# Moving the gate and shift blocks of the modulation one to three projections later in a diffusion-transformer layer

### What is the reference?

```python
def modulation(cond, w_mod, b_mod):
    m = jax.nn.silu(cond) @ w_mod + b_mod          # (1, 2048) @ (2048, 6*2048)
    return jnp.split(m, 6, axis=-1)
...
# for each of the two token groups:
sh1, sc1, ga1, sh2, sc2, ga2 = modulation(...)     # v = 0, 1, 2, 3, 4, 5 in the kernel
h = rms_norm(x, g_attn_pre) * (1 + sc1) + sh1
qa, ka, va, qb, kb, vb = project(h, w_in)          # 8 + 8 + 8 + 8 + 2 + 2 heads of 128
oa = neighbourhood_attention(qa, ka, va, ...)      # group A (latent tokens)
ob = attend(rope(rms(qb)), rope(rms(kb)) and cached keys, vb and cached values)
o = concat(oa, ob) @ w_out
x = x + ga1 * rms_norm(o, g_attn_post)
h = rms_norm(x, g_ffn_pre) * (1 + sc2) + sh2
x = x + ga2 * rms_norm(conv_ffn(h, w_up, conv_w, conv_b, w_down), g_ffn_post)
```

### What does the change do?

The three blocks of kvB move to later passes, and so do those behind them: qB0 now takes (2, 0), qB1 two blocks, kA1 two, vA1 three and qA1 four. In the order of loads, the weights of qB0 come directly behind those of kvB, and the later ones stand so that each block still precedes its use. All twelve blocks use s1.

```diff
-MODS = {"qA0": (), "kA0": (), "vA0": (), "kvB": ((2, 0), (2, 1), (2, 2)), "qB0": ((2, 3),), "qB1": ((3, 0),),
-        "kA1": ((3, 1), (3, 2)), "vA1": ((3, 3), (4, 0), (4, 1)), "qA1": ((4, 2), (4, 3))}
+MODS = {"qA0": (), "kA0": (), "vA0": (), "kvB": (), "qB0": ((2, 0),), "qB1": ((2, 1), (2, 2)),
+        "kA1": ((2, 3), (3, 0)), "vA1": ((3, 1), (3, 2), (3, 3)), "qA1": ((4, 0), (4, 1), (4, 2), (4, 3))}
...
-             ("c", 0, 2, E_AT), ("c", 0, 3, s2), ("vA0", WX_AT), ("kvB", s2), (2, 0), (2, 1), ("qB0", s0), (2, 2), ("qB1", s2), (2, 3),
-             ("kA1", s0), (3, 0), ("vA1", s2), (3, 1), (3, 2), ("qA1", s0), (3, 3), (4, 0), (4, 1), (4, 2), (4, 3)]
+             ("c", 0, 2, E_AT), ("c", 0, 3, s2), ("vA0", WX_AT), ("kvB", s2), ("qB0", s0), (2, 0), ("qB1", s2), (2, 1), (2, 2),
+             ("kA1", s0), (2, 3), (3, 0), ("vA1", s2), (3, 1), (3, 2), ("qA1", s0), (3, 3), (4, 0), (4, 1), (4, 2), (4, 3)]
...
-                    p.w_add("m%d_%d" % e, "mod", e, 16, WX_AT if e == (2, 1) else s1)
+                    p.w_add("m%d_%d" % e, "mod", e, 16, s1)
```

### Where does the old version spend its time?

One profiled execution on the slowest core, in us unless ns is written; L12 is line 12 of the kernel. 1 busy time (PEld: TensorE's weight loads), 2 busy tenths in 40 slices (PEclk: granted clock), 3 DMA queues, 4 the chain that ended last, 5 costly groups with the idle time before them and its releaser, 6 DMA issues.

```text
span 3132.8 us, 40076 instructions; the slowest of 8 cores (3123.7 to 3132.8 us)
## 1 busy us (share of the span) xinstructions
PE 2921.3 (93%) x15020; PEld 1372.7 (44%) x15020; DVE 1307.5 (42%) x1822; ACT 1027.4 (33%) x1787; POOL 290.7 (9%) x317
## 2 busy tenths in 40 slices
PE   3768899989999999999998998989999999999997
PEld 2324533444444444444444444544444444444443
DVE  2125733555541343443344445245540343442445
ACT  3035766544322220220225246644322220220223
POOL 0012500000100000001000000000000001001001
PEclk9779999999999999999999999999999999999999
DMA  9989565595948749948937897494946737747548
GB/s 199 149 122 155 82 91 81 89 178 151 120 54 118 86 55 108 91 62 111 109 53 172 145 171 105 88 166 138 125 58 89 93 53 91 81 58 92 74 68 127
DMA packets 362707, 333.64 MB, mean 106 GB/s; under 512 B 43478, under 2 KB 343302, under 8 KB 354582
## 3 DMA queue, kind: packets, MB, share of 16 engines
q0 software_dynamic: 331536, 263.48, 64.5%
q1 hardware_dynamic: 30982, 67.60, 6.9%
HBM read 533.68 MB, written 44.07 MB: 184 GB/s over the span
## 4 chain that ended last, share of the span: by engine, by line
PE 83%; DMA 6%; ACT 3%; DVE 3%; issue 2%; POOL 1%; SPq 1%; another core or an unknown queue 1%; DVEq 0%; ACTq 0%; POOLq 0%
PE PS L1205 39%; PE PS L1219 18%; PE PS L1179 7%; PE PS L1038 7%; PE PS L1035 4%; DMA M<-w_mod 3%; PE PS L1147 1%; PE PS L947 1%; PE PS L1164 1%; PE PS L1166 1%; DMA M<-xs 1%; DMA M<-w_in 1%; DMA M<-w_up 1%; SPq L1999 1%
## 5 line engine op out<-in xcount | busy, mean ns | idle before, releaser
L1205 PE MATMUL PS<-M 128*128 128x512 bf16 x5632 | 1221.5, 380 | 13.3 <-ACT M L1435 5.6
L1205 PEld LDWEIGHTS PS<-M 128*128 128x128 bf16 x5632 | 551.6, 98 | 681.0 <-issue 20.8
L1219 PE MATMUL PS<-M 128*128 128x512 bf16 x2816 | 613.8, 380 | 0.0
L1800 DVE SCALAR_TENSOR_TENSOR M<-PS,taps,M 128x1023 f32<-128x1023 f32 (+1 forms) x176 | 225.5, 1281 | 773.6 <-ACT M L1446 773.6
L1446 ACT ACTIVATE M<-PS,taps 128x1024 f32<-128x1024 f32 x176 | 211.7, 1204 | 940.1 <-PE PS L1205 940.1
L1219 PEld LDWEIGHTS PS<-M 128*128 128x128 bf16 x2816 | 275.3, 98 | 333.4 <-issue 6.1
L1038 PE MATMUL PS<-M 128*128 128x512 bf16 x1536 | 362.5, 385 | 9.7 <-DMA M<-w_in 8.9
L1803 DVE SCALAR_TENSOR_TENSOR M<-PS,taps,M 128x1023 f32<-128x1023 f32 (+1 forms) x176 | 225.5, 1281 | 18.7 <-DVE M L1800 0.5
L1179 PE MATMUL PS<-M 128*128 128x512 bf16 x1024 | 227.0, 383 | 1.6 <-ACT M L1393 0.8
L1038 PEld LDWEIGHTS PS<-M 128*128 128x128 bf16 x1536 | 149.0, 99 | 172.8 <-issue 23.1
L1820 DVE TENSOR_TENSOR M<-PS,M 128x512 f32<-128x512 f32 x192 | 127.0, 687 | 234.0 <-PE PS L1219 234.0
(11 more groups left out here) (181 smaller groups left out, 2147.1 us busy)
## 6 DMA issues: line engine op xcount, KB each, us to landing
M<-w_up POOLq DMA_DIRECT2D x80, 1024.0 KB, 17.7
M<-w_mod POOLq DMA_DIRECT2D x24, 2048.0 KB, 30.2
M<-w_down POOLq DMA_DIRECT2D x32, 1408.0 KB, 12.8
M<-w_in POOLq DMA_DIRECT2D x18, 2048.0 KB, 22.6
M<-xs SPq DMA_DIRECT2D x16, 1024.0 KB, 13.4
M<-w_out POOLq DMA_DIRECT2D x8, 2048.0 KB, 24.7
M<-xp SPq DMA_DIRECT2D x16, 1024.0 KB, 8.2
ys<-M SPq DMA_DIRECT2D x8, 1024.0 KB, 6.0
```

The source lines that it names most:

```text
L1205: m = e.matmul(out=bank(pb + tb), lhsT=W[:, c, hf * 256 + ci * 128:hf * 256 + (ci + 1) * 128], rhs=hT[:, c, tb * 512:(tb + 1) * 512], star ...
L1219: m = e.matmul(out=bank(b), lhsT=gT[:, k, t * 128:(t + 1) * 128], rhs=W[:, k, :], start=k == 0, stop=k == 10)
L1800: e.scalar_tensor_tensor(out=a3[:, :, 1:ln], in0=p3[:, :, 0:ln - 1], scalar=taps[:, 0, ch:ch + 1], in1=a3[:, :, 1:ln], op0=ALU.mult, op1=A ...
```

### How fast was the old version?

| what | value |
|---|---|
| time, median of 3 runs | 3130.84 us (3130.3 to 3139.36) |
| profiled execution: its time / its span on the slowest core | 3134.34 us / 3132.8 us |
| spans of the 8 cores | 3123.7 to 3132.8 us |
| granted TensorE clock, mean of a core | 0.974 to 0.977 |
| busy: PE, DVE, ACT, POOL | 93%, 42%, 33%, 9% |
| DMA queue of GpSimd (q0), share of 16 engines | 64.5%, 263.48 MB |
| chain of work that ended last | PE 83%, DMA 6%, ACT 3%, DVE 3% |

### What happened to the run time?

The edit cost 0.95% of the run time.

The changed kernel is slower: 1.0095 times the time of the kernel before, 95% interval 1.0056 to 1.0135, which is 30 us more (18 to 42). Several executions ran disturbed and are left out; the two that count took 3157.96 and 3166.92 us, against 3129.6 to 3139.36 in four of the kernel before. The forecast was 3155 us, 3139 to 3169.

What follows compares the result with a forecast made beforehand. TensorE runs in fixed order and is nearly always busy, so weights that land late were taken to cost the time. Early projections -6, last projection +21 and output weights +9 gave +24 us: 3155 us, range 3139 to 3169.

Steps and rivals of the forecast that it cites:

- The gain of 6 us in the early projections: TensorE's waits for blocks behind the group B keys and the third of the group A values vanish: -6.0 us.
- The last projection, +21 us: Four blocks through one slot, each load begun after the previous block's use: four times 17.8, 71 us instead of 50.5.
- The first block is worst: In the last projection, its load starts as the projection does, and two tiles to cover it need only 6.92 us.
- slow restart: In the last projection, slow restarts of TensorE hide inside the load periods of about 17.8 us; no time added.
- The output weights, +9 us: At the last projection's end a whole load, 15 us, is left in the queue instead of about 6: +9 us.
- The price of a block's load: A gate or shift block's load alone takes at least 16.2 us; in a queue, about 15 us per 2 MB.
- the 24 us: Whole kernel: the sum -6 + 21 + 9 = +24 us, giving 3155 us.
- The named way to the other side: Lone block needs 12 to 13 us, only the first stalls, output weights keep slack: 3133 us; faster 0.03, same 0.10.

### Why was the prediction right?

The change costs time (1.0095, interval 1.0056 to 1.0135, about 30 us) because it puts four blocks of 2 MB into the last input projection, all through one slot. Each load there begins only when the block before it is used, so that projection takes 69.1 us instead of 50.5, as the median of the cores (8 of these 18.6 us go with the second place below; the rest is TensorE's own work and stops there). And a whole output-weight load is still in the queue at its end, behind which the last output weights come so late that the output projection stops for 8.9 to 12.8 us. With only the use of blocks (4, 0) and (4, 1) moved there, and nothing else changed (the late half of the change), the kernel was slower by 26 us (1.0083). With the blocks of the group B keys moved on as in the change, and the last two projections left as they were (the early half), it was faster by 6 us (0.998). With a second place for every other block of the last projection the whole change cost 5 us (1.0017). So the cause is shown: made alone it costs nearly the whole, left out it costs nothing, and with a second place most of it is gone.

Point by point:

- **The gain of 6 us in the early projections** was forecast from two waits for blocks that would vanish. The early half alone gave 0.998, 6 us, and there the stretch to the end of the group A values was 5.7 us shorter: 4.0 us of waits (median of the cores before), and matmuls that had run slower behind a wait. In the kernel before, eight matmuls behind the wait for the fourth block of the vector sh2 (v = 3) took 3.53 us, the next eight of that projection 1.73. With the whole change the stretch shrank by 9.7 us; two blocks that left it are worth about 2 more, and about 2 were not traced.
- **The last projection, +21 us,** was forecast as a chain of four times 17.8 us, 71 us. The profiled core showed 19.6, 17.7, 16.5 and 19.4 us from issue to issue, 73.1 in all, and the median core 69.1: +18.6 us. The chain held from the second block on, with 16.5 us in the median; the first period, 18.9 to 20.1 us on the eight cores, was not the load's but TensorE's own, as the next point shows. That four times 17.8 came so near is in part luck.
- **"The first block is worst", one step inside that sum, was wrong.** TensorE did not wait for it at all; its three waits, 10.2 us on the profiled core, were for the second to the fourth block. Three things cover the first load. The last block of sh2 (v = 3) now falls at the very end of the values, and TensorE's transposes of that vector take a PSUM bank that the next projection needs; VectorE copies it out only behind a reciprocal of 3.37 us, so TensorE stood 3.8 us. Then its first 32 matmuls took 9.47 us instead of 7.07, so this slow restart did not hide inside a load, as the forecast had it. Last, a first unit of attention scores stands ahead of the block in TensorE's order and waits 1.81 us for ScalarE, as it did before, too. The block began 591.91 - 573.90 = 18.0 us after the issue of its load.

  TensorE's timeline after shows all of it in two lines, and below them stand 20 us by engine, first before, then after (stretch, us, PE, PEld, DVE, ACT, POOL busy, granted clock, DMA share, GB/s; before, the last projection begins only 5.8 us into this stretch):

```profile
578.79 9.47 PE L1035 MATMUL PS<-M 128*128 128x512 bf16 x32 [3.79 <-DVE modcols L1638]
...
591.91 1.05 PE L1013 MATMUL PS<-M,scT 128*32 128x512 bf16 x16
```

```profile
575.00:595.00 20.00, 17.58 (x106) 7.95 (x104) 11.33 (x14) 6.44 (x11) 0.74 (x1) 1.00 0.58 94
```

```profile
575.00:595.00 20.00, 14.39 (x75) 6.14 (x75) 9.48 (x13) 1.87 (x4) 0.74 (x1) 0.83 0.61 106
```

  The granted clock was 1.00 of full speed before and 0.83 after, in a stretch that holds those 3.8 us of idleness; 0.83 is a mean of two levels. Where TensorE stood idle for all of 704 to 712 us, waiting for output weights, it was 0.50. The Trainium skill, "TensorE: Matmul & The Clock Gate", section "What's actually happening", says that the clock has two levels, 1.2 and 2.4 GHz, and that the lower one is what an idle engine falls to; the trace agrees with its 0.50 and 1.00.
- **So the last projection has two limits, and the prediction saw only one.** With a second place for the blocks it took 60.7 us without any wait for a block, not 50.5. The 10 us between are TensorE's own: two more blocks (2 us), the 3.8 us behind VectorE, 2.9 us of slower matmuls there (9.96 instead of 7.07 for the first 32), and about 1.5 that was not traced further. By the trace some 7 of these 10 hang on where the last block of sh2 falls; no run moved that block alone. The one slot costs the remaining 8 us of that stage, and another 8 (169.7 against 161.7) in the next, since the output weights start later.
- **The output weights, +9 us,** were sized as a whole load of 15 us left in the queue at the end of the last projection, where 6 were left before and the last output load came just in time. The wait was 8.9 to 12.8 us, and without the first output load it was zero on every core, with the stage back at 156.4 us (156.6 before). So that load brings the wait about, as forecast, but the size has another make-up. 11.2 us of queue were left instead of 3.2 (medians), and before, the last load had been there 3 to 7 us ahead of its use. What the forecast did not have is SyncE's queue: as the output projection begins, SyncE issues two loads of 1 MB (`xs`). Before, they met the last output load in its final 1 to 5 us; after, they ran beside most of it. First before, then after, SyncE's issue and the time to landing of the last three output loads, issued 1.15 us apart:

```profile
674.28 1.48 SPq L2020 DMA_DIRECT2D M<-xs  x2
DMA to landing us min/median/max: 18.8/30.4/44.1
```

```profile
690.49 0.99 SPq L2020 DMA_DIRECT2D M<-xs  x2
DMA to landing us min/median/max: 24.8/37.7/63.8
```

  So the last load landed 14.9 us behind the one ahead of it before, and 27.3 us after; on the eight cores 13.9 to 14.9 and 23.7 to 27.3. In all six profiled kernels the cores with such a late last load (22.6 us or more) are those that waited, and the others had 12.8 to 17.2 us and waited for 0.5 us at most. At the earlier pace (14.3 us, median) the wait would have been 1 to 3 us: an estimate from these landings, since no run leaves the `xs` loads out. That +9 met the wait is therefore partly luck. The stage grew by 13.1 us in the median: beside the wait, matmuls ran slower around it (9.77 us for the first 32 on the profiled core, 7.07 where the clock was full).
- **The price of a block's load,** taken as 16.2 us or more, was that of the slowest core before: on the other seven the quickest block load landed in 12.5 to 14.7 us. After, the quickest took 12.5 to 14.0 us on the eight cores, with a median of 17.6 on the profiled one. The Trainium skill, "HBM Reference", section "Specifications (TRN2)", gives a core about 358 GB/s when both cores of a pair stream, and "DMA: Bandwidth & Descriptors", section "Anatomy of one DMA", a fixed 2.0 us; with 4 MB read as float32 that makes an estimate of 13.7 us. The four loads of the last projection after landed in 12.5 to 17.6 us, on both sides of it; the trace decides.
- **What the sum left out:** everything behind the output projection was 8.6 us shorter after (medians), and 4.7 to 5.2 us shorter with the late half alone, with two places and without the first output load. The stretch up to the end of the context tokens' projections and the end behind the last matmul shrank by about 3 and 4 us. No run here isolates the cause. The terms that were forecast came to 22 us in the medians (-9.7 + 18.6 + 13.1), against 24, and to 33 on the slowest core, which sets the time; there 8.9 come off again behind the output projection. So the 24 us fit the sum of the stages well, and that they fit the total, too, owes something to luck.

The named way to the other side, that a lone block needs only 12 to 13 us between issue and use, did not happen for the chain: some of its loads landed in 12.5 to 13 us, but from issue to issue the changed kernel took 14.5 to 20.3 us on its eight cores, and no core's last projection less than 66.4 us.

### What carries over to other kernels?

A load whose place is freed by the use of the load before it costs its whole latency per use, so count the uses in each stage: the stage lasts at least as long as that chain, and where its own work covers one of the loads, as here the first, that link counts with the work's length. Then look at what stands in the queue when the stage ends, since the next stage's weights start behind it, and at what another queue starts meanwhile: one load left over there pushed the last output load beside two loads of SyncE, and TensorE waited 9 to 13 us. Work moved out of a stage where it was waited for is a gain only if it lands in a stage that has slack: here moving the blocks of the group B keys on was worth 6 us, and moving two blocks into the last projection cost 26.

### What was not expected of the hardware?

VectorE's reciprocal of 128x512 took 3.37 us and held up TensorE by 3.8 us, through a PSUM bank that another, tiny VectorE copy (0.19 us) had to clear first. Behind that stop TensorE's first 32 matmuls took 8.4 to 10.0 us instead of 7.07, on the cores of the four kernels that have it, so a stop of 3.8 us cost 5 to 7. Loads of the same 2 MB landed 12.5 to 17.6 us after their issue in the one-slot chain, and what sets this spread was not traced; in the full queue of the kernel with two places they landed 12.4 to 14.7 us apart. And where two loads of 1 MB from another engine's queue ran beside a 2 MB load, it landed about 24 us behind the one ahead of it instead of about 14.
